# Gram products shared by both scan directions, decay and mask of the attention scores added on VectorE, and norm weights multiplied ahead of the join

## The diff under test

Scan: of the two visits of a chunk the earlier one makes the Gram matrix; ScalarE copies it to one of four buffers, and the later visit reads it there. The buffers of the rows of decays go from two a direction to one, and those of `far` from two to one. Attention: the products for decay and mask are taken out; the decays go to DRAM and come back spread over the partitions, and VectorE adds them and the mask into the score buffer, from which the maximum and the exponential are taken. Join: the rows are multiplied by the norm's weights when their squares are summed, and one operation scales them and adds the residual.

```diff
+    def weigh(self, dve, rows):
+        for q, n, t in rows:
+            dve.wait_ge(self.sem["post_squared"], n + 1)
+            dve.tensor_tensor(self.M(t), self.M(t), self.gain, ALU.mult).then_inc(self.sem["gained"], 1)
+
     def post_inverse(self, dve, g):
         c = self.numbers(g)
+        if self.residual:
+            self.weigh(dve, self.rows(g)[:-1])
         dve.wait_ge(self.sem["post_squared"], c.stop)
         dve.tensor_scalar(self.post_ss[:, c], self.post_ss[:, c], 1.0 / D, EPS, ALU.mult, ALU.add) \
             .then_inc(self.sem["post_mean"], 1)
+        if self.residual:
+            self.weigh(dve, self.rows(g)[-1:])
         dve.wait_ge(self.sem["post_rooted"], g + 1)
         dve.reciprocal(self.post_inv[:, c], self.post_rms[:, c]).then_inc(self.sem["post_inverse"], 1)
     def join(self, dve, g):
         dve.wait_ge(self.sem["post_inverse"], g + 1)
         for q, n, t in self.rows(g):
-            dve.scalar_tensor_tensor(out=self.M(t), in0=self.M(t), scalar=self.post_inv[:, n:n + 1], in1=self.gain,
-                                     op0=ALU.mult, op1=ALU.mult).then_inc(self.sem["gained"], 1)
             if self.residual:
                 dve.wait_ge(self.sem["gained"], n + 1)
-                dve.tensor_tensor(self.X(t), self.X(t), self.M(t), ALU.add).then_inc(self.sem["joined"], 1)
+                dve.scalar_tensor_tensor(out=self.X(t), in0=self.M(t), scalar=self.post_inv[:, n:n + 1], in1=self.X(t),
+                                         op0=ALU.mult, op1=ALU.add).then_inc(self.sem["joined"], 1)
...
# delta_scan
+    def own_gram(d, s):
+        return s < other(d, s)
-        far = core.sb(own, "d_far", 2, GQ, TOP)
+        far = core.sb(own, "d_far", GQ, TOP)
-        RW = core.sb(own, "d_rows", 2, 2, GQ, P)
+        RW = core.sb(own, "d_rows", 2, GQ, P)
+        grams = core.sb(own, "d_grams", KEPT, GQ, P)
             def gram(d, s):
+                if not own_gram(d, s):
+                    return
# delta_scan, ScalarE, after the rows' exponentials
+                for d in (FWD, BWD):
+                    if own_gram(d, s):
+                        before = ORDER[d][s] - KEPT
+                        wait(act, dvm[d], s, "ge")
...
+                        act.activation(grams[:, ORDER[d][s] % KEPT], B[d][1], ACT.Copy).then_inc(acm[d].sem, 1)
                 if s == 0:
                     act.wait_ge(rows_turned, 1)
                     act.activation(turned[0:ROWS, :], B[BWD][3][0:ROWS, 0, :], ACT.Copy).then_inc(rows_copied, 1)
# delta_scan, VectorE, lower
+                if own_gram(d, s):
+                    wait(dve, pem[d], s, "gram")
+                    raw = B[d][1]
+                else:
+                    wait(dve, acm[1 - d], other(d, s), "gram")
+                    raw = grams[:, t % KEPT]
-                    dve.tensor_tensor(L[rows, d], B[d][1][rows, :, rows], E[rows, d, :, rows], ALU.mult)
+                    dve.tensor_tensor(L[rows, d], raw[rows, :, rows], E[rows, d, :, rows], ALU.mult)
...
# forgetting_attention
+            sp.wait_ge(decays_copied, 1)
+            sp.dma_start(kept, C[0:FH, :]).then_inc(decays_kept, 16)
+            sp.wait_ge(decays_kept, 16)
+            for p in range(pairs):
+                for r, h in enumerate(heads):
+                    sp.dma_start(CR[h, p, :], kept[2 * p + r, :].partition_broadcast(FD)).then_inc(decays[p], 16)
             core.ring.feed(sp, last_load)
...
                 if u >= DEPTH:
-                    pe.wait_ge(exped, u - DEPTH + 1)
+                    pe.wait_ge(added, 2 * (u - DEPTH) + 1)
                 bank = core.bank[u % DEPTH]
-                pe.matmul(bank[:, 0:w], pick[0:FH, 2 * p:2 * p + 2, :].rearrange("p h c -> p (h c)"), C[0:FH, 0:w],
-                          start=True, stop=False)
-                pe.matmul(bank[:, w - P:w], core.ident[:], mask[:, s % 2, :], start=False, stop=False)
                 for h in heads:
-                    last = pe.matmul(bank[h, 0:w], QT[h, p, s * FD:(s + 1) * FD], KT_[h, p, 0:w], start=False, stop=True)
+                    last = pe.matmul(bank[h, 0:w], QT[h, p, s * FD:(s + 1) * FD], KT_[h, p, 0:w], start=True, stop=True)
...
-                act.activation(Pr[:, b, 0:w], core.bank[b][:, 0:w], ACT.Exp, bias=nm[:, b:b + 1],
+                act.activation(Pr[:, b, 0:w], Pr[:, b, 0:w], ACT.Exp, bias=nm[:, b:b + 1],
                                accum_out=sm[:, b:b + 1]).then_inc(exped, 1)
...
-                dve.tensor_reduce(nm[:, u % DEPTH:u % DEPTH + 1], core.bank[u % DEPTH][:, 0:width(u)], AX.X, ALU.max,
+                if u >= DEPTH:
+                    dve.wait_ge(turned, u - DEPTH + 1)
+                dve.tensor_tensor(scores[:, 0:w], core.bank[u % DEPTH][:, 0:w], CR[:, p, 0:w], ALU.add).then_inc(added, 1)
+                dve.wait_ge(added, 2 * u + 1)
+                dve.tensor_tensor(scores[:, w - P:w], scores[:, w - P:w], mask[:, s % 2, :], ALU.add).then_inc(added, 1)
+                dve.wait_ge(added, 2 * u + 2)
+                dve.tensor_reduce(nm[:, u % DEPTH:u % DEPTH + 1], scores[:, 0:w], AX.X, ALU.max,
                                   negate=True).then_inc(maxed, 1)
```

More of the change, by code:

```diff
@@ L66, in at, with __init__ @@
         return step * len(self.names) + self.names.index(name) + 1
+class StepMarks:
+    def __init__(self, sem, steps):
+        self.sem, self.steps = sem, steps
+    def at(self, step, name):
+        return sum(len(names) for names in self.steps[:step]) + self.steps[step].index(name) + 1
 class Ring:
@@ L188 @@
 LEVELS = [1, 2, 4, 8, 16, 32, 64]
+KEPT = 4
 def flat_rows(ap):
@@ L468, in join @@
         for q, n, t in self.rows(g):
-            dve.scalar_tensor_tensor(out=self.M(t), in0=self.M(t), scalar=self.post_inv[:, n:n + 1], in1=self.gain,
-                                     op0=ALU.mult, op1=ALU.mult).then_inc(self.sem["gained"], 1)
             if self.residual:
                 dve.wait_ge(self.sem["gained"], n + 1)
-                dve.tensor_tensor(self.X(t), self.X(t), self.M(t), ALU.add).then_inc(self.sem["joined"], 1)
+                dve.scalar_tensor_tensor(out=self.X(t), in0=self.M(t), scalar=self.post_inv[:, n:n + 1], in1=self.X(t),
+                                         op0=ALU.mult, op1=ALU.add).then_inc(self.sem["joined"], 1)
+            else:
+                dve.scalar_tensor_tensor(out=self.M(t), in0=self.M(t), scalar=self.post_inv[:, n:n + 1], in1=self.gain,
+                                         op0=ALU.mult, op1=ALU.mult).then_inc(self.sem["gained"], 1)
     def wait_joined(self, engine, g, q):
@@ L1029, in delta_scan @@
     DVM += ["out", "fade", "state"]
-    ACM = ["gap", "decay", "rowexp"] + ["ct2"] + [f"{x}{s}" for s in LEVELS[2:] for x in ("tr", "ct")] + ["new"]
+    ACM = ["gap", "decay", "rowexp", "gram"] + ["ct2"] + [f"{x}{s}" for s in LEVELS[2:] for x in ("tr", "ct")] + ["new"]
     SMALL, TOP = LEVELS[:-1], LEVELS[-1]
@@ L1033, in delta_scan, with other @@
     halves = (slice(0, TOP), slice(TOP, P))
+    def other(d, s):
+        return ORDER[1 - d].index(ORDER[d][s])
+    def own_gram(d, s):
+        return s < other(d, s)
     with ExitStack() as own, core.stage("pe_f", "pe_b", "dve_f", "dve_b", "act_f", "act_b", "pool_f", "pool_b",
                                         "cleared", "summed_f", "summed_b", "rows_turned", "rows_copied", "rows_kept",
-                                        "rows_f0", "rows_f1", "rows_b0", "rows_b1") as (
+                                        "rows_f", "rows_b") as (
             block, pe_f, pe_b, dve_f, dve_b, act_f, act_b, pool_f, pool_b, cleared, summed_f, summed_b, rows_turned,
-            rows_copied, rows_kept, rows_f0, rows_f1, rows_b0, rows_b1):
-        first_rows, rows_here = (summed_f, summed_b), ((rows_f0, rows_f1), (rows_b0, rows_b1))
-        pem = [Marks(x, *PEM) for x in (pe_f, pe_b)]
+            rows_copied, rows_kept, rows_f, rows_b):
+        first_rows, rows_here = (summed_f, summed_b), (rows_f, rows_b)
+        pem = [StepMarks(x, [PEM if own_gram(d, s) else PEM[1:] for s in range(TT)]) for d, x in ((FWD, pe_f), (BWD, pe_b))]
         dvm = [Marks(x, *DVM) for x in (dve_f, dve_b)]
-        acm = [Marks(x, *ACM) for x in (act_f, act_b)]
+        acm = [StepMarks(x, [ACM if own_gram(d, s) else ACM[:3] + ACM[4:] for s in range(TT)])
+               for d, x in ((FWD, act_f), (BWD, act_b))]
         pom = [Marks(x, *POM) for x in (pool_f, pool_b)]
@@ L1111, in _ @@
                 for d in (FWD, BWD):
-                    if s >= 3:
-                        wait(sp, acm[d], s - 2, "rowexp")
+                    if s >= 2:
+                        wait(sp, acm[d], s - 1, "rowexp")
                     n = (ORDER[d][s] * 2 + d) * GH + h0
-                    sp.dma_start(RW[:, d, s % 2], row_dram[n:n + GQ, :].partition_broadcast(P)) \
-                        .then_inc(rows_here[d][s % 2], 16)
+                    sp.dma_start(RW[:, d], row_dram[n:n + GQ, :].partition_broadcast(P)) \
```

(66 more changed lines are left out.)

## What the kernel has to compute

```python
# first part, layer 0: gated delta rule, forward and reversed in time, 8 heads of 128
lower = where(strict, einsum('id,jd->ij', k * beta, k) * decay, 0)     # k k^T per chunk and head
# second part, layer 0: forgetting attention, 8 heads of 64, 512 tokens
c = cumsum(log_f, axis=1)
s = einsum('bhqd,bshd->bhqs', qb, k) * scale + c[t] - c[s]
s = where(s_pos <= q_pos, s, -inf)
m = einsum('bhqs,bshd->bqhd', softmax(s), v)
# second part, both layers
def rmsnorm(x, g):
    return x * rsqrt(mean(x * x, axis=-1) + 1e-6) * g
x = x + rmsnorm(mixer(h), mix_post_g[layer])
h = rmsnorm(x, ffn_pre_g[layer])
x = x + rmsnorm(swiglu(h), ffn_post_g[layer])
```

## Where the time went without the edit

| | before |
|---|---|
| median of 3 runs | 4472.39 us |
| lowest, highest | 4469.45, 4480.24 us |
| profiled execution, its time | 4468.36 us |
| its span | 4466.2 us |
| PE busy | 3918.4 us, 88% |
| DVE busy | 1967.3 us, 44% |
| ACT busy | 950.7 us, 21% |
| POOL busy | 474.0 us, 11% |

### Its profile

The page is one execution under the profiler, slowest core; times in us unless marked ns, Lnnn a source line. Parts: engine busy times, 40 slices in busy tenths (PEclk is TensorE's granted clock), DMA queues, the critical chain, the costliest instruction groups (busy, mean ns, idle before and its releaser), DMA issues. The chain is left out here.

```text
span 4466.2 us, 66355 instructions
## 1 busy us (share of the span) xinstructions
PE 3918.4 (88%) x27976; PEld 2569.0 (58%) x27976; DVE 1967.3 (44%) x3633; ACT 950.7 (21%) x2285; POOL 474.0 (11%) x582
## 2 busy tenths in 40 slices
PE   5989999995999969899899687775998999898998
PEld 3577568772444436565677332232457878457877
DVE  2667457555222213463655411113135455565455
ACT  3434334411000012341531100001122000341000
POOL 0023013100111110340510011110000000000000
PEclk8999999997999989899999799998999999999999
DMA  5510430026999961211212699995201222122221
GB/s 202 188 40 7 151 105 17 20 77 242 384 386 387 392 229 38 71 44 57 86 51 73 236 390 390 391 399 182 92 24 57 95 76 90 57 81 75 85 85 52
DMA packets 249350, 681.61 MB, mean 153 GB/s; under 512 B 17105, under 2 KB 35166, under 8 KB 249054
## 3 DMA queue, kind: packets, MB, share of 16 engines
q1 hardware_dynamic: 234462, 656.39, 39.3%
q0 software_dynamic: 14592, 20.98, 2.3%
HBM read 653.90 MB, written 23.43 MB: 152 GB/s over the span
## 5 line engine op out<-in xcount | busy, mean ns | idle before, releaser
L716 PE MATMUL bank<-hT_b,weight_ring 128*128 128x384 f32 x1792 | 589.6, 489 | 3.1 <-PEq L178 2.4
L716 PEld LDWEIGHTS bank<-hT_b,weight_ring 128*128 128x128 f32 x1792 | 337.7, 190 | 248.9 <-issue 24.0
L2906 PE MATMUL bank<-weight_ring,xs_b 128*32 128x512 f32 x2640 | 318.6, 635 | 61.6 <-DMA weight_ring<-in_moe_w_up 55.4
L2906 PE MATMUL bank<-weight_ring_extra_b,xs_b 128*32 128x512 f32 x2480 | 275.3, 594 | 33.4 <-DMA weight_ring_extra_b<-in_moe_w_up 33.4
L2906 PEld LDWEIGHTS bank<-weight_ring,xs_b 128*32 128x32 f32 x2640 | 84.4, 116 | 269.8 <-issue 185.0
L2963 ACT ACTIVATE moe_silu_b<-bank 128x256 f32<-128x256 f32 x80 | 25.5, 383 | 1002.8 <-PE bank L2906 1002.8
L2139 PE MATMUL bank<-mixed_b,swiglu_sums_b 128*128 128x256 f32 x1056 | 235.2, 379 | 4.1 <-DVE swiglu_sums_b L2186 4.1
L2974 DVE TENSOR_SCALAR xs_b<-bank,factor_b,mod_b 128x64 f32<-128x64 f32 (+1 forms) x384 | 95.4, 324 | 298.2 <-PE bank L2889 298.2
L2139 PEld LDWEIGHTS bank<-mixed_b,swiglu_sums_b 128*128 128x128 f32 x1056 | 200.5, 190 | 32.0 <-issue 4.9
L2875 POOL DMA_INDIRECT residual<-moe_out_b,slot_row_parts x80 | 124.0, 1549 | 723.1 <-DVE moe_out_b L2988 708.5
L2906 PEld LDWEIGHTS bank<-weight_ring_extra_b,xs_b 128*32 128x32 f32 x2480 | 78.6, 110 | 208.5 <-issue 177.5
(11 more groups left out here) (532 smaller groups left out, 6808.1 us busy)
## 6 DMA issues: line engine op xcount, KB each, us to landing
weight_ring_extra_b<-in_moe_w_down SPq DMA_DIRECT2D x34, 2048.0 KB, 25.6
weight_ring<-in_moe_w_gate SPq DMA_DIRECT2D x66, 1024.0 KB, 16.5
weight_ring<-in_moe_w_up SPq DMA_DIRECT2D x66, 1024.0 KB, 20.1
weight_ring_extra_b<-in_moe_w_gate SPq DMA_DIRECT2D x62, 1024.0 KB, 17.6
weight_ring_extra_b<-in_moe_w_up SPq DMA_DIRECT2D x62, 1024.0 KB, 19.1
weight_ring<-in_moe_w_down SPq DMA_DIRECT2D x30, 2048.0 KB, 23.9
weight_ring<-in_ada_w SPq DMA_DIRECT2D x24, 2048.0 KB, 8.0
weight_ring<-in_ssd_w_in SPq DMA_DIRECT2D x12, 2048.0 KB, 8.0
```

What stands on the lines that cost most here:

```text
L716: last = pe.matmul(acc, w[:, k, c * P:(c + 1) * P], hT[:, k, h * half:(h + 1) * half], start=(k == 0), stop=(k == KT - 1))
L2906: last = pe.matmul(in_bank(g)[lanes[c], :], xs[:, e % 2, kt, g * GROUP:(g + 1) * GROUP], w[:, k, :, c * COLS:(c + 1) * COLS], start=(kt == 0),
```

## Expected

The prediction took TensorE to bound attention before and VectorE after, with other bounds in join and scan. Gains of 15 us (attention) and 6 us (join), less 1 us (scan), made 20 us, so 4452 us, likely 4441 to 4463.

## Timing with the edit

New time over old: 0.9954, so close to no change.

| | before | after |
|---|---|---|
| median | 4476.93 us (7 runs) | 4451.59 us (7 runs) |
| lowest, highest | 4469.45, 4488.27 us | 4446.35, 4484.23 us |
| ratio, 95% interval | | 0.9954, 0.9938 to 0.9970 |
| profiled execution, its time; span | 4468.36; 4466.2 us | 4455.66; 4453.5 us |
| PE busy | 3918.4 us | 3884.2 us |

The kernel is faster by about 20.6 us (0.46% of 4477 us; 13 to 28 us by the interval).

A forecast was written before the change was run, and what follows sets the result against it.

The forecast's parts named there:

- TensorE paces attention before, VectorE after: Forgetting attention: TensorE sets 2.8 us a unit; without its decay and mask products VectorE becomes the bound, about 2.0 us.
- 64 us for VectorE's work and 4 to 5 us of stalls: Attention after: 32 units of about 2.0 us on VectorE, plus stalls by the product with the values.
- The two waits of VectorE on itself: Attention, each unit: VectorE waits twice on its own results, about 0.1 us each, within about 2.0 us a unit.
- About 5 us for the decays' way through DRAM: Attention: the decays go through DRAM first, a cost of about 5 us against the gain.
- 15 us from attention: Forgetting attention: estimated gain 15 us, from 88.6 us for the 32 maxima, with the DRAM way counted against it.
- 6 us from the join: Join behind the projections: two operations of 1.28 and 1.23 us a row become one on the path; sum 6 us.
- up to 2.5 us in each down-projection: Join in the down-projections: gain up to 2.5 us, as fewer products cover it there.
- 1.3 us more at the end: Join, last pair of rows: gains 1.3 us only in the last layer; elsewhere ScalarE's moves hold the path.
- the mixers' 0.5 us: Join in the two mixers: about 0.5 us gained, the next combination having started 0.28 us after the last add.
- Nothing from the Gram products: Scan: Gram products (1.06 us) run while VectorE works without a gap through the step join; removal gives nothing.
- about 1 us lost at step 0 of each scan: Scan, step 0: the later copy of the rows costs about 1 us in each scan.
- The rival: Attention and projection behind: half-idle TensorE gets a lower clock, projection products take twice their time, 4485 us; slower 0.04.

The follow-up runs named there:

- the dead products: The changed kernel with TensorE again making products as large as decay's and mask's, overwritten by those with the queries; 4488.44 us, 1.0023 of the kernel before.

## Review

### Why the prediction was right, and where its terms were off

The forecast was 4452 us, within 4441 to 4463; 4451.6 us was measured. The main cause of the gain is attention: two products a unit were taken off TensorE, which set the pace there, part of the time at its lower clock. With the attention part of the change alone the kernel ran at 0.9956 of before (19.7 us less), with the whole change at 0.9954 (20.6 us less). Putting products of the same size back on TensorE, with all else changed, took the time to 1.0023 of before. That forecast and median meet within 1 us is in part luck: the forecast started from a median of 4472.4 us over three runs where seven gave 4476.9 us, and several of its terms were wrong by some us and stood against each other, as the list shows.

- *TensorE paces attention before, VectorE after.* Right. Before, TensorE was busy all 88.6 us between first and last maximum and VectorE 28.6 us; after, TensorE 48.9 of 63.6 us and VectorE 50.8 us. That TensorE's product with the values stalls VectorE was foreseen too: one add waited 1.80 us behind it. After, the pace is VectorE's only in part, as the next item shows.
- *64 us for VectorE's work and 4 to 5 us of stalls, 68 to 69 us in sum.* Measured 63.6 us with the stalls. Two terms were mis-sized, and the errors stood against each other. VectorE waited 9.4 us for TensorE's scores, 6.2 us of it in three waits behind the product with the values; the other 54.2 us are 1.7 us a unit in place of 2.0 us. The steps between maxima were 1.4 to 1.8 us for units of 128 and 2.0 to 2.2 us for those of 512, stalls apart. A unit of the changed kernel behind such a stall:

```profile
3277.14 0.56 DVE L2552 TENSOR_TENSOR probs_b<-bank,neg_c_rows_b 128x384 f32<-128x384 f32 x1 [1.80 <-PE bank L2460]
3277.74 0.29 DVE L2554 TENSOR_TENSOR probs_b<-probs_b,causal_b 128x128 f32<-128x128 f32 x1
3278.06 0.55 DVE L2556 TENSOR_REDUCE neg_max_b<-probs_b 128x1 f32<-128x384 f32 x1
3278.53 0.15 DVE L2533 RECIPROCAL row_inverse_b<-row_sum_b 128x1 f32<-128x1 f32 x1
```

  The two waits of VectorE on itself, taken as 0.1 us each, are 0.03 and 0.04 us here, and the reciprocal starts 0.08 us before the maximum's record ends, so the durations of a unit do not simply add up.
- *About 5 us for the decays' way through DRAM.* Mis-sized, and no row of the kernel before had priced it: 8.0 us (10.05 us from the copy of the decays to the first maximum, in place of 2.05 us). The store of the decays was issued at 3226.2 us and the loads behind it at 3231.4 us, so the store took 5.2 us to release them; the loads landed 2.9 us (median) after their issue. Two weight loads issued at 3218.1 and 3221.5 us still moved 386 GB/s in the window from 3226 to 3229 us; that the store waited for them is read from this, not tested. The Trainium skill, in DMA: Bandwidth & Descriptors, section "Anatomy of one DMA — SWDGE (gpsimd) path", puts the fixed cost of a transfer at about 2 us; this store was issued by SyncE and so is on another path, and its 5.2 us are more than that.
- *15 us from attention.* Measured 17.0 us in the pair of traces (25.0 us gained behind the first maximum, 8.0 us lost ahead of it) and 19.7 us by time. The estimate took the 88.6 us as the stage's price, but the first 8 of its units ran at a granted clock of 0.53. Windows of the kernel before, the first and second 8 units (behind the bounds and length of a window stand the busy us of PE, of its weight loads, of DVE, ACT and POOL, each with its instructions, then the granted clock as a share of the full one, the DMA share and GB/s):

```profile
3217.64:3246.79 29.15, 29.15 (x77) 11.38 (x78) 7.12 (x22) 6.58 (x22) 0.00 (x0) 0.53 0.11 39
3246.79:3267.17 20.38, 20.38 (x101) 9.47 (x102) 7.58 (x24) 7.84 (x25) 0.00 (x0) 1.00 0.00 1
```

  And the same units of the changed kernel, at clocks of 0.81:

```profile
3235.55:3249.43 13.88, 9.13 (x40) 3.26 (x40) 12.70 (x38) 6.77 (x22) 0.00 (x0) 0.81 0.12 39
3249.43:3267.19 17.76, 14.44 (x70) 5.37 (x68) 13.35 (x40) 8.29 (x26) 0.00 (x0) 0.81 0.00 0
```

  The first 8 units gained 15.3 us, the next 2.6 us. At the full clock 8 units took 20.4 us before, so 8.8 us of the gain stand against a stretch at the lower clock, which the forecast had inside its 88.6 us without naming it; without it, attention would have gained 17.0 - 8.8 = 8.2 us in this pair, by estimate. The changed kernel was granted the lower clock at times too (0.53 from 3237 to 3241 us, 0.50 from 3253 to 3257 us), but its second 8 units, at 0.81, took only 0.8 us more than its third, at 0.90. Such a stretch was in all three traces with the old attention (88.6, 94.6 and 99.3 us from first to last maximum), so it is no accident of one trace.
- *6 us from the join: 0.5 us in each mixer, up to 2.5 us in each down-projection, 1.3 us more at the end.* Near in sum. With the join's part of the change alone, the tails (from the first squares behind a projection's first pair to the last row moved for the next stage) were 6.7 us shorter in the two down-projections, the time 5.8 us (0.9973 to 1.0001 of before). The down-projections gave 2.5 us each, as their products were there when the join ended. In the last layer the second pair's adds ended 8.78 us after the last sum of `mixed` began before and 7.03 us after: 1.75 us. The term that failed is the mixers' 0.5 us: the odd mixer gained nothing, and the first 0.4 us, which it gained with the attention part alone too. In the first mixer VectorE came to its next sum of products earlier and waited 2.44 us for the products, against 0.28 us before.
- *Nothing from the Gram products, about 1 us lost at step 0 of each scan.* Right as a mechanism: VectorE's path through a step border stayed 4.24 us, and with the scan's part of the change alone TensorE waited 1.22 us in the first scan and 1.47 us in the second for the turned rows. Step 0 became 1.2 us longer in the first scan, and about 0.8 us in the second (36.5 us, against 35.7 us for the old scan at the same clock). The sum in the forecast counted this loss once, though it names two scans: about 2.0 us in place of 1. The time alone, 1.0009 of before (0.9991 to 1.0027), cannot show it.
- *The rival, a half-idle TensorE at a lower clock in attention, and in the projection behind it, which then takes twice its time.* It did not come: TensorE was busy 48.9 of 63.6 us in attention, the window from 3314 to 3330 us after, at the head of the projection, had a granted clock of 1.00, and the mean clock between first and last maximum was 0.85 before and after.

Not explained: attention started 9.9 us later in the trace after. Of this 5.6 us arose in the two scans, 1.0 us ahead of them and 3.3 us behind them. One step of the second scan took 39.4 us there in place of 32.2 us, at a granted clock of 0.58 from 780 to 800 us, where the trace before has 1.00. With the scan's part alone all its steps behind the first took 32.2 to 32.4 us; with the dead products added to the changed kernel the same step took 39.5 us again. Whether the change as a whole brings this on is not shown. The other few microseconds, in the stages between, were not followed up.

### What to carry to other kernels

Before moving work between engines, add up each engine's operations for one unit of the loop: the gain is the step from the old engine's pace to the new one's, less what the first unit waits for; count in the waits of the new engine for the old one (9.4 us here), and check at which clock the old pace was measured. An operation taken out of a chain gains only where the next operation's other input is already there; where it then waits for products, as in the mixers, little or nothing is gained (0.4 and 0.0 us), and where it does not, as in the down-projections, the whole of it counts (2.5 us). A copy put into an engine's queue for later use delays everything behind it in that queue, also what it has nothing to do with: the copy of the turned rows, behind two Gram copies, cost 0.8 to 1.2 us a scan.

### What the runs showed of the hardware

- TensorE was granted half its full 2.4 GHz, so 1.2 GHz, while its records show it at work without a gap. Windows of the kernel before, ahead of and in attention (columns as above):

```profile
3203.00:3213.00 10.00, 8.52 (x20) 3.42 (x18) 3.00 (x4) 0.60 (x1) 0.00 (x0) 1.00 0.38 126
3213.00:3223.00 10.00, 9.02 (x46) 5.41 (x47) 3.50 (x15) 2.58 (x7) 0.00 (x0) 0.76 0.80 296
3223.00:3233.00 10.00, 10.00 (x25) 3.85 (x25) 1.83 (x6) 2.02 (x9) 0.00 (x0) 0.50 0.01 2
```

  The clock fell at the start of attention in all three traces with the old attention, for different lengths: its maxima took 88.6, 94.6 and 99.3 us. With the new one, two traces gave 63.6 and 64.3 us at mean clocks of 0.82 to 0.85, also with stretches at the lower level. What makes the clock fall there was not tested.
- VectorE's sums of two tensors cost nearly the same from PSUM and from SBUF: 0.28 and 0.29 us for 128 columns. From SBUF 1024 columns took 1.222 us. The Trainium skill, in VectorE: DVE Perf Modes, section "The TRN2 errata — SBUF-src ops pay a fixed extra latency per instruction", gives (N + 151) / 0.96 ns for a float32 add of two tensors. That is 291 and 1224 ns by estimate, and for the sums from SBUF the trace agrees.
